# Contiguous first inputs, layer-norm statistics on folded columns, later stages' inputs loaded behind the taps, and early work on tile 0

**Profile.** How to read it: one execution, slowest core, us unless ns; L and a number is a source line. 1 busy time by engine, 2 the same in 40 slices (tenths; PEclk the granted TensorE clock), 3 DMA queues, 4 the chain that set the end, 5 groups by cost and what they waited for, 6 DMA issues and landing times.

```text
span 520.8 us, 11449 instructions; the slowest of 8 cores (515.5 to 520.8 us)
## 1 busy us (share of the span) xinstructions
PE 501.5 (96%) x4258; PEld 470.6 (90%) x4258; DVE 388.0 (74%) x791; ACT 322.1 (62%) x706; POOL 139.5 (27%) x237
## 2 busy tenths in 40 slices
PE   6999999989999999999999999999999999999895
PEld 4898999978989999999999999999789999999894
DVE  1959998978987877767774766447866888887994
ACT  3756444556568876777772644421676887777782
POOL 0000000002215644444460101222331455555020
PEclk9899999999999999999999999999999999999899
DMA  7997887990586765545765444184972949999961
GB/s 162 303 312 221 209 251 201 254 284 31 172 107 228 232 180 205 194 163 191 260 254 200 147 168 157 42 266 163 198 249 81 317 150 321 313 320 303 334 224 41
DMA packets 21185, 109.47 MB, mean 210 GB/s; under 512 B 4514, under 2 KB 7330, under 8 KB 10890
## 3 DMA queue, kind: packets, MB, share of 16 engines
q1 hardware_dynamic: 21130, 108.74, 67.9%
HBM read 107.29 MB, written 1.45 MB: 209 GB/s over the span
## 4 chain that ended last, share of the span: by engine, by line
PE 64%; DVE 10%; issue 9%; POOL 6%; DMA 5%; SPq 3%; ACT 2%; DVEq 0%; POOLq 0%
PE PS L1424 15%; PE PS L1422 15%; PE PS L1438 14%; PE PS L1508 6%; PE PS L1451 4%; DMA RAW<-in_w_pw 3%; POOL SL L1344 3%; PE PS L1636 2%; PE PS L1722 2%; POOL T L1355 2%; PE PS L1456 2%; DVE LO L838 2%; DMA TAPS<-in_w_taps 1%; DVE HP L843 1%; PE PS L1671 1%
## 5 line engine op out<-in xcount | busy, mean ns | idle before, releaser
L838 DVE TENSOR_TENSOR LO<-RAW,HI 128x1024 bf16<-128x1024 f32 (+1 forms) x115 | 150.3, 1326 | 15.4 <-ACT HI L588 15.3
L588 ACT ACTIVATE HI<-RAW 128x1024 fp32r<-128x1024 f32 (+1 forms) x113 | 125.0, 1127 | 25.2 <-PE PS L1438 14.7
L1422 PE MATMUL PS<-HP,HI 128*128 128x260 f32 (+2 forms) x496 | 131.3, 298 | 0.0
L1424 PE MATMUL PS<-HP,HI 128*128 128x260 f32 (+2 forms) x496 | 125.3, 287 | 0.0
L1422 PEld LDWEIGHTS PS<-HP,HI 128*128 128x128 f32 x496 | 93.5, 189 | 1.0
L1424 PEld LDWEIGHTS PS<-HP,HI 128*128 128x128 f32 x496 | 93.4, 188 | 0.1
L1344 POOL TENSOR_TENSOR SL<-SL,RS 128x260 f32<-128x260 f32 (+1 forms) x44 | 52.8, 1200 | 65.6 <-ACT SL L720 65.6
L1438 PE MATMUL PS<-HB,LO 128*128 128x260 bf16 (+2 forms) x496 | 67.2, 278 | 0.0
L1438 PEld LDWEIGHTS PS<-HB,LO 128*128 128x128 bf16 x496 | 43.5, 97 | 9.7
L1508 PE MATMUL PS<-XP,TAPS 128*128 128x130 f32 x372 | 42.9, 275 | 1.4 <-DMA TAPS<-in_w_taps 1.4
L1508 PEld LDWEIGHTS PS<-XP,TAPS 128*128 128x128 f32 x372 | 42.3, 190 | 1.8 <-issue 1.6
(11 more groups left out here) (211 smaller groups left out, 975.9 us busy)
## 6 DMA issues: line engine op xcount, KB each, us to landing
RAW<-in_w_in SPq DMA_DIRECT2D x37, 1024.0 KB, 6.8
RAW<-in_w_dn SPq DMA_DIRECT2D x14, 1408.0 KB, 8.7
RAW<-in_w_pw SPq DMA_DIRECT2D x11, 1024.0 KB, 11.0
TAPS<-in_w_taps SPq DMA_DIRECT2D x14, 704.0 KB, 7.8
RAW<-in_w_q SPq DMA_DIRECT2D x4, 1024.0 KB, 7.1
XRAW<-in_w_in SPq DMA_DIRECT2D x4, 1024.0 KB, 6.5
RAW<-in_w_o SPq DMA_DIRECT2D x3, 1024.0 KB, 5.8
XRAW<-in_w_dn SPq DMA_DIRECT2D x2, 1408.0 KB, 13.1
```

The costliest lines, as they stand in the source:

```text
L588: F_(HI[:, u % PARTS, lo:hi], raw_unit(u)[:, lo:hi], ACT.Copy).then_inc(s_hi, 1)
L838: v.tensor_tensor(LO[:, u % PARTS, lo:hi], raw_unit(u)[:, lo:hi], HI[:, u % PARTS, lo:hi].bitcast(F32), ALU.subtract).then_inc(s_lo, 1)
L1422: mm(out, HI[:, u % PARTS, w], hi[:, k, c:], start=k == 0, stop=False)
L1424: mm(out, HI[:, u % PARTS, w], lo[:, k, c:], start=False, stop=False)
```

**Timings so far.**

- time before, median of 3 runs: 526.72 us (525.1 to 581.72)
- the profiled execution's own time: 522.57 us
- its span, slowest of 8 cores: 520.8 us (515.5 to 520.8)
- TensorE (PE) busy: 501.5 us, 96%
- VectorE (DVE) busy: 388.0 us, 74%
- ScalarE (ACT) busy: 322.1 us, 62%
- GpSimd (POOL) busy: 139.5 us, 27%
- DMA: 109.47 MB, mean 210 GB/s; 21185 packets, 4514 of them under 512 B

**Task.**

```python
def _conv_module(h, hist, w_pw1, b_pw1, w_dw, b_dw, ln_g, ln_b, w_pw2, b_pw2):
    a = h @ w_pw1 + b_pw1                                  # (T, 1024) @ (1024, 2048)
    glu = a[..., :D_MODEL] * jax.nn.sigmoid(a[..., D_MODEL:])
    full = jnp.concatenate([hist, glu], axis=1)
    c = _causal_dwconv(full, w_dw, b_dw)                   # 31 taps, one filter for each channel
    c = jax.nn.silu(_layernorm(c, ln_g, ln_b))             # mean and variance over 1024 channels
    return c @ w_pw2 + b_pw2, full[:, -(CONV_WIDTH - 1):]

def _trunk(...):
    for i in range(DEPTH):
        h = _rmsnorm(x, norm_mix[i])
        out = _conv_module(h, ...) if i % 2 == 0 else _swa_mixer(h, ...)
        x = x + out
        x = x + _conv_ffn(_rmsnorm(x, norm_ffn[i]), ...)
    return _rmsnorm(x, norm_final)
```

**Change tried.** The change does six things. (1) The inputs that come first (x, the gains, the first weight unit in its three parts) are laid out in DRAM so that each load reads one contiguous block; the convolution history has 31 instead of 30 columns, so that it fills its buffer in one run for each partition. (2) The matrix of 1/1024 is written on chip by GpSimd. (3) Half of the mask, the feed-forward history, the feed-forward parameters and the two other constant matrices are loaded after the third set of taps. (4) Four of the ten VectorE taps of tile 0 are done right after its gated values are ready, and ScalarE does the sigmoid, the phases and the columns of the convolution in step m = 1 before it splits the unit that it split first. (5) The sums for the layer norm are folded: the statistics of 262 columns are put on two halves of the partitions, 132 columns each, so that the square, subtraction, root and reciprocal have 132 columns; two products spread the mean and the inverse deviation over all partitions and columns again. (6) The 12 products that nothing reads become 3 behind each spreading.

```diff
...
 SETS = 3
+EARLY_TAPS = 4
...
 FIRST = 2
-WARM, WARM_NORM = 7, 12
+WARM, WARM_MEAN, WARM_ROOT = 7, 3, 3
+FOLD, FOLDED = 64, 132
 BANKS = 5
...
             SUMQ = sb("SUMQ", [P, N0], F32, s)
-            RSTD = sb("RSTD", [P, N0], F32, s)
+            RSTD = sb("RSTD", [P, FOLDED], F32, s)
+            MEANF = sb("MEANF", [P, FOLDED], F32, s)
+            ZMEAN = sb("ZMEAN", [P, 2 * P - FOLD], F32, s)
             M0 = sb("M0", [P, N0], F32, s)
             MU = sb("MU", [P, N0], F32, s)
-            MU2 = sb("MU2", [P, N0], F32, s)
+            MU2 = sb("MU2", [P, FOLDED], F32, s)
             with ExitStack() as t:
...
+        def fold_at(j):
+            return min(j * FOLDED, N0 - FOLDED)
+        def fold_mean(j):
+            return ZMEAN[:, P - FOLD * (j + 1):2 * P - FOLD * (j + 1)]
         def raw_unit(u):
...
             half = UNITS[0][2] * P
-            sp.dma_start(RAW[:, 0, 0:FIRST * P], a["w_pw1"][0][:, 0:FIRST * P]).then_inc(s_raw_first, 16)
-            sp.dma_start(PAR[:, PG:PB1], a["par"][:, PG:PB1]).then_inc(s_gains, 16)
+            sp.dma_start(RAW[:, 0, 0:FIRST * P], a["w_first"]).then_inc(s_raw_first, 16)
+            sp.dma_start(PAR[:, PG:PB1], a["gains"]).then_inc(s_gains, 16)
             for i in range(4):
-                sp.dma_start(X[:, 2 * i:2 * i + 2, :], a["x"][:, 2 * i:2 * i + 2, :]).then_inc(s_x[i], 16)
+                sp.dma_start(X[:, 2 * i:2 * i + 2, :], a["x"][i]).then_inc(s_x[i], 16)
                 if i == 0:
-                    sp.dma_start(RAW[:, 0, FIRST * P:half], a["w_pw1"][0][:, FIRST * P:half]).then_inc(s_raw_second, 16)
-                    sp.dma_start(CONST[:, 1, :], a["const"][:, 1, :]).then_inc(s_meanc, 16)
-            sp.dma_start(RAW[:, 0, half:2 * half], a["w_pw1"][0][:, half:2 * half]).then_inc(s_raw[0], 16)
-            for i in (0, 2):
-                sp.dma_start(CONST[:, i, :], a["const"][:, i, :]).then_inc(s_const, 16)
-            sp.dma_start(PAR[:, PB1:NPAR], a["par"][:, PB1:NPAR]).then_inc(s_par, 16)
+                    sp.dma_start(RAW[:, 0, FIRST * P:half], a["w_second"]).then_inc(s_raw_second, 16)
+            sp.dma_start(RAW[:, 0, half:2 * half], a["w_third"]).then_inc(s_raw[0], 16)
+            sp.dma_start(PAR[:, PB1:PFW], a["conv_par"]).then_inc(s_par, 16)
             load(1)
-            sp.dma_start(MASK[:, :], a["mask"]).then_inc(s_mask, 16)
-            sp.dma_start(HS[:, :, 0:HIST], a["hist"]).then_inc(s_hist, 16)
-            sp.dma_start(STF[:, :, :, :], a["state_ffn"]).then_inc(s_mask, 16)
+            sp.dma_start(MASK[:, 0:HALO], a["mask_halo"]).then_inc(s_mask_halo, 16)
+            sp.dma_start(HS[:, :, :], a["hist"]).then_inc(s_hist, 16)
             load_taps(0)
...
             load_taps(2)
+            sp.dma_start(MASK[:, HALO:NX], a["mask_rest"]).then_inc(s_mask, 16)
+            sp.dma_start(STF[:, :, :, :], a["state_ffn"]).then_inc(s_mask, 16)
+            sp.dma_start(PAR[:, PFW:NPAR], a["ffn_par"]).then_inc(s_ffn_par, 16)
+            for i in (0, 2):
+                sp.dma_start(CONST[:, i, :], a["const"][i // 2]).then_inc(s_const, 16)
             for n in range(SETS, 2 * KT):
...
             for m in range(KT):
-                if m >= 1:
+                if m >= 2:
                     split_hi(U_PW1 + m + AHEAD)
...
                     conv_columns(m - 1, 1)
+                if m == 1:
+                    split_hi(U_PW1 + 1 + AHEAD)
                 if m >= 2:
...
-            act.wait_ge(s_sum, SUMS_AT[2])
-            F_(MU2[:, :], PS[:, 7, 0:N0], ACT.Square).then_inc(s_mu2, 1)
             act.wait_ge(s_var, 1)
-            F_(ROOT[:, 0:N0], MU2[:, :], ACT.Sqrt, bias=EPSC).then_inc(s_root, 1)
+            F_(ROOT[:, 0:FOLDED], MU2[:, :], ACT.Sqrt, bias=EPSC).then_inc(s_root, 1)
             for m in range(KT):
...
                 if mask:
+                    dve.wait_ge(s_mask, 16 * 2)
                     v.tensor_tensor(RSM[:, 0:n], RS[:, r % 2, 0:n], MASK[:, NX - n:NX], ALU.mult).then_inc(s_rsm, 1)
...
             dve.wait_ge(s_par, 16)
-            dve.wait_ge(s_mask, 16 * 2)
+            dve.wait_ge(s_mask_halo, 16)
...
-            def taps_of(m):
-                for k in range(PHASES * DVE_STEPS[m]):
+            def taps_of(m, first=0, end=None):
+                for k in range(PHASES * DVE_STEPS[m])[first:end]:
                     src, tap = GLU[:, m, k:k + LAST - HIST], par(PTAP + m * CW + k)
...
                     tail_begun()
+                    taps_of(0, end=EARLY_TAPS)
                 if m == 2:
...
                 if m >= 1:
-                    taps_of(m - 1)
+                    taps_of(m - 1, EARLY_TAPS if m == 1 else 0)
                     take_conv(m - 1)
...
+            dve.wait_ge(s_fmean, 1)
+            v.tensor_copy(MEANF[:, :], PS[:, 5, 0:FOLDED]).then_inc(s_fm, 1)
+            dve.wait_ge(s_fm, 1)
+            v.tensor_tensor(MU2[:, :], MEANF[:, :], MEANF[:, :], ALU.mult).then_inc(s_mu2, 1)
+            dve.wait_ge(s_mu2, 1)
             dve.wait_ge(s_sum, SUMS_AT[2])
-            dve.wait_ge(s_mu2, 1)
-            v.tensor_tensor(MU2[:, :], PS[:, 5, 0:N0], MU2[:, :], ALU.subtract).then_inc(s_var, 1)
+            v.tensor_tensor(MU2[:, :], PS[:, 0, 0:FOLDED], MU2[:, :], ALU.subtract).then_inc(s_var, 1)
+            dve.wait_ge(s_mub, 1)
             v.tensor_copy(MU[:, :], PS[:, 7, 0:N0]).then_inc(s_mu, 1)
-            dve.wait_ge(s_mu, 1)
             def centre(i):
...
                 pair = CONV[:, 2 * i:2 * i + 2, :]
-                v.tensor_tensor(pair, pair, RSTD[:, :].unsqueeze(1).broadcast_to((P, 2, N0)), ALU.mult).then_inc(s_nv, 1)
+                v.tensor_tensor(pair, pair, PS[:, 5, 0:N0].unsqueeze(1).broadcast_to((P, 2, N0)), ALU.mult).then_inc(s_nv, 1)
...
+            dve.wait_ge(s_root, ROOTS.index("layer norm") + 1)
+            v.reciprocal(RSTD[:, :], ROOT[:, 0:FOLDED]).then_inc(s_rstd, 1)
+            dve.wait_ge(s_mu, 1)
             centre(0)
-            dve.wait_ge(s_root, ROOTS.index("layer norm") + 1)
-            v.reciprocal(RSTD[:, :], ROOT[:, 0:N0]).then_inc(s_rstd, 1)
-            dve.wait_ge(s_rstd, 1)
+            dve.wait_ge(s_rstb, 1)
             dve.wait_ge(s_centred, 1)
             for m in range(2):
-                v.tensor_tensor(CONV[:, m, :], CONV[:, m, :], RSTD[:, :], ALU.mult).then_inc(s_nv, 1)
+                v.tensor_tensor(CONV[:, m, :], CONV[:, m, :], PS[:, 5, 0:N0], ALU.mult).then_inc(s_nv, 1)
             centre(1)
...
             g.memset(EPSC, EPS).then_inc(s_eps, 1)
+            g.memset(ZMEAN[:, 0:P - FOLD], 0.0).then_inc(s_zmean, 1)
+            g.memset(ZMEAN[:, P - FOLD:P], 1.0 / D).then_inc(s_zmean, 1)
+            g.memset(ZMEAN[:, P:2 * P - FOLD], 0.0).then_inc(s_zmean, 1)
+            g.memset(MEAN, 1.0 / D).then_inc(s_meanc, 1)
...
+            def fold(b, src, first, final):
+                for j in range(P // FOLD):
+                    last = mm(PS[:, b, 0:FOLDED], fold_mean(j), src[:, fold_at(j):fold_at(j) + FOLDED],
+                              start=first and j == 0, stop=final and j == P // FOLD - 1)
+                return last
+            def spread(b, src):
+                for j in range(P // FOLD):
+                    at = fold_at(j)
+                    pick = CONST[:, 0, FOLD * j:FOLD * j + 1].broadcast_to((P, P))
+                    last = mm(PS[:, b, at:at + FOLDED], pick, src, start=True, stop=True)
+                return last
             def add_sums():
-                pe.wait_ge(s_m0, 1)
+                pe.wait_ge(s_zmean, 3)
                 pe.wait_ge(s_sumc, KT - 2)
-                mm(PS[:, 7, 0:N0], MEAN, SUMC[:, :], start=True, stop=False)
+                fold(5, SUMC[:, :], True, False)
+                pe.wait_ge(s_ev, 2 * KT)
                 pe.wait_ge(s_sqd, KT - 2)
-                mm(PS[:, 5, 0:N0], MEAN, SUMQ[:, :], start=True, stop=False).then_inc(s_sum, 1)
+                fold(0, SUMQ[:, :], True, False).then_inc(s_sum, 1)
                 pe.wait_ge(s_conv, KT)
-                mm(PS[:, 7, 0:N0], MEAN, CONV[:, KT - 1, :], start=False, stop=True)
-                add_square(2 * KT - 1, N0, 5)
+                fold(5, CONV[:, KT - 1, :], False, True).then_inc(s_fmean, 1)
+                pe.wait_ge(*square_made(2 * KT - 1))
+                fold(0, square_at(2 * KT - 1, N0), False, True).then_inc(s_sum, 1)
...
                     if k == 1:
-                        pe.wait_ge(s_meanc, 16)
+                        pe.wait_ge(s_meanc, 1)
                     if k >= 1:
...
-            for i in range(WARM_NORM):
-                mm(PS[:, 6, 0:2 * P], IDENT, CONST[:, 0:2, :], start=True, stop=True)
+            def warm_norm(n):
+                for i in range(n):
+                    mm(PS[:, 6, 0:2 * P], IDENT, CONST[:, 0:2, :], start=True, stop=True)
+            pe.wait_ge(s_const, 32)
+            pe.wait_ge(s_m0, 1)
+            pe.wait_ge(s_fm, 1)
+            spread(7, MEANF[:, :]).then_inc(s_mub, 1)
+            warm_norm(WARM_MEAN)
```

(41 more changed lines are left out.)

**Effect.** The kernel now needs 1.2% less time.

The changed kernel took 518.69 us (median of 4 runs, 517.65 to 520.05) against 525.91 us for the kernel before on the same chip, a ratio of 0.9877 with a 95% interval of 0.9853 to 0.9901: 1.2% faster, 5.2 to 7.7 us. The profiled execution took 517.65 us, its slowest core spans 515.9 us.

The account below looks back on a forecast made before the run. Limits: arriving data in the first 17 us, the matrix engine from about 44 us through the taps, small steps at the norm. 2.3 + 1.2 + 0.7 = 4.2 us, counted as 4 off about 526: 522.0 us, range 517.5 to 526.

Parts of the forecast that it names:

- Start: First 17 us: no mean matrix by DMA and four late inputs out of the early queue give back 2.0 to 2.5 us.
- contiguous sources alone I price low: First loads: contiguous DRAM sources by themselves gain little, since the runs in each partition stay as long; no size given.
- the idle time of 4.3 us: First 17 us: the matrix engine is busy 12.70 us, so its 4.3 us of idle time bounds the gain.
- Tile 0: Before the first mean: four taps moved ahead take 2 us off the chain, so the 1.23 us matrix-engine wait goes: 1.2 us.
- what might take some back: Taps that wait for their DMA after 100 us may reduce the gain, from 4.2 to 4 us.
- Norm: Layer norm: the reciprocal falls from 1.78 to about 0.9 us, two spreading products and a copy are added; net 0.7 us.
- The order of the other inputs: Start: four late inputs leave the early queue, counted within the 2.0 to 2.5 us there.
- The slower side: Inputs behind the taps delay a weight unit, fewer fillers at the norm drop the clock: 532 us; chance of slower 0.02.

**Why the prediction was right in direction and range, and wrong in its main term.**

The prediction was 522.0 us with a range of 517.5 to 526, from a sum of 4.2 us: 2.3 at the start, 1.2 at tile 0, 0.7 at the norm. Measured were 518.69 us against 525.91, a ratio of 0.9877 (5.2 to 7.7 us). Direction and range held. The sum was too small: by the end of the norm the trace shows 5.7 us, and the first term lacks 1.6 us.

These are the marks of all kernels that were run, medians of the eight cores of one execution each, in us. "Low product" is the first product with a low weight part, "last column" the last convolved column. The ratio is to the kernel before on the same chip, with its 95% interval:

| kernel | second pair of x | low product | first mean | last column | time |
|---|---|---|---|---|---|
| before | 11.80 | 21.93 | 42.28 | 113.92 | 1 |
| changed | 9.53 | 18.00 | 37.60 | 109.10 | 0.9877 (0.9853 to 0.9901) |
| strided layout back | 11.10 | 20.66 | 40.26 | 110.59 | 0.9915 (0.9886 to 0.9944) |
| strided layout, six filler products | 11.44 | 19.92 | 39.52 | 110.27 | 0.9874 (0.9855 to 0.9894) |
| mean matrix by DMA, contiguous | 9.35 | 17.82 | 37.42 | 108.64 | 516.62 us against 524.27, one execution |
| mean matrix by DMA, strided | 11.97 | 22.22 | 41.82 | 112.44 | 520.68 us against 524.98, one execution |
| other inputs ahead of the taps | 8.75 | 17.42 | 38.69 | 109.47 | 0.9917 (0.9886 to 0.9947) |
| tile 0 as before | 8.99 | 17.40 | 38.67 | 109.41 | 0.9867 (0.9827 to 0.9908) |

**The main cause of the gain is the contiguous layout of the first loads.** The first product with a low weight part moved from 21.93 to 18.00 us, 3.9 us of the 5.6 us that the trace shows by the first down product. With only the strided layout put back it stood at 20.66 us, and with the strided layout and the mean matrix by DMA at 22.22 us, the whole start of before; with contiguous sources and the mean matrix by DMA it stood at 17.8 us. So where the matrix comes by DMA, as in the kernel before, the layout is worth 4.4 us at the start and 3.8 us at the last convolved column, of the 4.8 us by which that column moved. With the matrix written on chip it is worth 2.7 and 1.5 us. The matrix itself matters only where the sources are strided (1.6 us at the start), and the order of the other inputs did not matter for the start (17.4 us with them in front). Contiguous sources with both of these as before were not run.

The times are a weaker witness than these marks. The strided layout alone cost 0.4% (2.0 us), with intervals that overlap, and with filler products it cost nothing that could be told. A later start is partly made up: from the first mean to the last column these two took 70.3 and 70.5 us (medians), the changed kernel 71.2.

**Start, foreseen as 2.0 to 2.5 us: mis-sized, and given to the wrong part.** The step that failed is "contiguous sources alone I price low, since the runs in each partition stay as long". The pieces in SBUF are indeed as long as before, but in the first 8 us core 1 moved 105 GB/s at a DMA share of 0.70 with strided sources and 140 GB/s at 0.65 with contiguous ones, with all other loads the same. The DMA records of the traces tell which load it was. The second part of the weight unit comes in 128 pieces of 3072 bytes. On every core of the four kernels with strided sources such a piece took 0.40 to 0.51 us on the mean, and on every core of the four with contiguous sources 0.14 to 0.27 us. The pieces of x (2336 bytes: 0.12 to 0.16 us strided, 0.14 to 0.17 contiguous) and of the third part (4096 bytes: 0.16 to 0.17 and 0.19 to 0.24 us) took no longer when they were strided. So x came late by what stood around it in the queue, as far as this shows. No run made x or the weight unit alone contiguous, and what in the memory or in the DMA engines slows that one load was not tested. The Trainium skill, page "DMA: Bandwidth & Descriptors", section "Latency and other measured facts", tells of copies that slow down at row pitches of 2 MiB and more and advises contiguous tiles; here the rows of the first weight unit lie 8 KB apart and those of x 9.1 KB, far below these pitches. This case's runs agree with the advice in direction (18.00 against 20.66 us at the first low product), and say nothing on those pitches.

The gain at the start has two halves. The second pair of x tiles was used at 9.53 instead of 11.80 us, 2.3 us, the very amount forecast for all of it. And behind it, the work from there to the first low product took 8.37 instead of 9.95 us, 1.6 us, because the granted clock no longer fell. These are core 1 and core 0 of the kernel before from 10 to 17 us:

```profile
core 1: us, PE busy (x) PEld busy (x) DVE busy (x) ACT busy (x) POOL busy (x), PEclk, DMA share, GB/s
10.00:17.00 7.00, 4.96 (x15) 3.57 (x15) 4.17 (x11) 5.47 (x12) 0.00 (x0) 0.76 0.99 355
```

```profile
core 0: us, PE busy (x) PEld busy (x) DVE busy (x) ACT busy (x) POOL busy (x), PEclk, DMA share, GB/s
10.00:17.00 7.00, 5.94 (x27) 4.47 (x28) 5.15 (x15) 6.03 (x12) 0.00 (x0) 1.00 1.01 354
```

Core 0 alone kept the full clock of 2.4 GHz, and it alone did that stretch in 8.37 us; the seven others fell to 1.2 GHz for a part and took 9.85 to 11.04 us. Where the strided layout kept its late x but six filler products filled the wait, the clock stayed full on all cores and six of eight took 8.36 to 8.40 us. With the strided layout and no fillers, the two cores that kept the full clock had stood idle 1.80 and 1.86 us for the second pair, the six others 2.09 to 2.79 us. The Trainium skill, page "TensorE: Matmul & The Clock Gate", section "Why this matters for your kernels", advises against idle gaps between bursts of matmuls, as they bring the lower clock; the trace agrees in direction, with TensorE idle for 2.0 us before 11.31 us and for 0.6 us before 12.70 us in the slowest core of the kernel before. An idle time alone does not settle it: core 2 of the changed kernel waited 2.25 us for its first pair and kept the full clock. The forecast named the low clock and read 0.90 from 0 to 17 us, but took the idle time of 4.3 us as its bound, which leaves the slow products out, since they count as busy.

**Tile 0, foreseen as 1.2 us: the wait was there and went, but less of it reached the end.** The forecast took the 1.23 us from the slowest core. On the median core the stretch from the first low product to the first mean went from 20.1 to 19.6 us, 0.5 us. With the tile-0 work put back on top of the faster start it was 20.97 us, so the move was worth 1.4 us there: the earlier start had exposed more of it. At the last convolved column 0.3 us of this was left as measured, or 0.9 us when both are counted from their start, and the time did not change by what the intervals can tell (ratio 0.9867 without the move, 0.9877 with it). The stretch up to that column also waits for the loads of the tap matrices, and the waits for them are longer in the changed kernel. These are core 0 of the changed kernel, in the tap products right behind the first mean, and then its slowest core, in those of the last tile:

```profile
41.93 2.25 PE L1541 MATMUL PS<-XP,TAPS 128*128 128x130 f32 x18 [1.22 <-DMA TAPS<-in_w_taps]
```

```profile
105.44 3.81 PE L1541 MATMUL PS<-XP,TAPS 128*128 128x130 f32 x32 [1.64 <-DMA TAPS<-in_w_taps]
```

The waits for taps between 40 and 112 us are 0 to 1.9 us on a core before, 0 to 1.2 with the tile-0 work put back, and 0 to 3.6 in the changed kernel. The forecast had named this as what might take some back, and counted 0.2 us for it. That these waits swallow a part of the gain is read from one execution of each kernel and not shown: other kernels with the move have 0 to 1.6 us (matrix by DMA, contiguous) and 0 to 1.3 us (other inputs in front), and the intervals of the times would hide 2 us or more.

**Norm, foreseen as 0.7 us: held.** The stretch from the last convolved column to the first division took 5.28 to 5.29 us on every core before and 4.40 on every core after, 0.88 us. The steps behind it, up to the first residual of the second pointwise product, took 13.20 instead of 13.11 us on the slowest core. The net is 0.8 us.

**The order of the other inputs, counted as part of the start, acts later.** With them ahead of the taps again the start stayed at 17.4 us, but the third weight unit came late and the first mean moved from 37.60 to 38.69 us; at the last convolved column 0.4 us of this was left. The ratio was 0.9917 (0.9886 to 0.9947), which overlaps that of the changed kernel.

**The slower side, 532 us by a delayed unit and a low clock at the norm, did not come about.** With 6 instead of 12 products that nothing reads, the granted clock from 114 to 140 us was 1.00 on all eight cores, and in the slowest core ScalarE did not wait for the weight unit that it splits at 36.47 us.

By the marks of the medians the sum in the trace is then 3.9 at the start, 0.8 from there to the first mean, 0.1 in the taps stage, 0.9 at the norm, less 0.1 behind it: 5.6 us in all by the first down product. The measured ratio stands for 5.2 to 7.7 us, so the marks leave nothing that needs another cause. The spans of these two executions differ by 4.4 us only (medians of the cores); with that goes a clock of 0.94 from 460 to 490 us on five cores of the changed one and on two of the one before, in a stretch where nothing was changed. Why it falls there is open.

**What to carry to other kernels.**

The loads that a kernel waits for at its start deserve one contiguous block each in DRAM, even if the piece for each partition stays the same: here this alone was worth 2.7 us at the end of the start, and 4.4 us with another small load in the queue. Of that, 1.5 and 3.8 us were left 90 us later, so follow a gain to a late mark before counting it. A late load can cost twice if TensorE stands idle for it, once for the wait and once for the clock behind it (six of eight cores here, 1.4 to 1.6 us each); so read the granted clock of the stretch behind the wait, core by core, and add it to the term. And a wait removed ahead of a stage that also waits for its loads may move into that stage: look for the next DMA wait before counting it.

**What the runs showed of the hardware.**

The same transfers in the same order, with the same pieces in SBUF, ran at 105 GB/s from strided and at 140 GB/s from contiguous sources over the first 8 us, at a busy share of 0.70 and 0.65. What took longer were the pieces of one load of 384 KB (3072 bytes each: 0.40 to 0.51 us against 0.14 to 0.27), and not the strided pieces of x or of the next load. From 10 to 17 us the order is reversed (336 against 296 GB/s on that core), so that the traffic caught up; it was the early rate that mattered. And the granted clock is a matter of each core: in one execution of the kernel with the strided layout, six cores with the same program fell to 0.76 from 10 to 17 us and two stayed at 1.00, and each fall cost 1.4 to 1.6 us.
